# A hybrid attention/S5/SSD/PEER block in fp32 on one core: the first projections in plain fp32 instead of split halves

## The chip, the cores and the metric

One Trainium2 chip; the program runs on one of its cores. A core has TensorE (matrix products into PSUM), VectorE, ScalarE, GpSimd (called POOL in the profile), SyncE, which here issues the plain DMAs, and 16 DMA engines. The metric is the device time of one launch in microseconds.

## The reference

Two layers of the same block over 256 tokens of width 1024, in fp32. Cut to the part around the change:

```python
for i in range(DEPTH):                                   # DEPTH = 2
    hn = rmsnorm(x, norm_mix[i])
    proj = hn @ w_in[i]                                  # 1024 x 6672
    q, k, v, s5_u, ssd_z, ssd_xbc, ssd_dt, gates = _split_in_proj(proj)
    branch_a = sliding_window_attention(q, k, v, attn_sinks[i]) @ w_attn_out[i]
    ys5 = gelu(s5_mixer(s5_u, ...))                      # complex linear recurrence over time
    branch_b = (ys5 @ s5_glu_a[i]) * sigmoid(ys5 @ s5_glu_b[i])
    branch_c = ssd_mixer(ssd_z, ssd_xbc, ssd_dt, ...) @ w_ssd_out[i]   # starts with a causal convolution
    g = sigmoid(gates.reshape(b, l, 3, D_MODEL))
    x = x + (g[:, :, 0] * branch_a + g[:, :, 1] * branch_b + g[:, :, 2] * branch_c) @ w_o[i]
    x = x + memory_cross_attention(...)
    x = x + peer_ffn(rmsnorm(x, norm_ffn[i]), ...)       # 8 heads, 16 of 16384 experts each, per token
return rmsnorm(x, norm_final)
```

The widths behind the change: u 512, q 512, k 128, v 128, the convolution's channels xbc 1280.

## The kernel before

**Stages.** Each layer has a mixer part (the projections, attention, S5, SSD, the merge, the cross attention) and an expert part, in which 512 indirect DMAs in both layers together gather expert rows. Five engines run programs of their own, written out by hand, each in a fixed order; semaphores tie them together.

**Weights.** All weights of a layer's mixer part lie in DRAM as 88 units of 128 x 1024 values. They come through `ring`, four slots in SBUF; unit n lies in slot n % 4. Units 0 to 3 are the memory's keys and values, 4 to 23 (`U_UQKVX`) hold u (4 to 7), q (8 to 11), k (12), v (13) and xbc (14 to 23), one tile of 128 output channels over all 1024 inputs each; then come z (24 to 31), the gates and the rest. SyncE (line 293) refills slot n % 4 with unit n + 4.

**Split products.** TensorE multiplies fp32 values as two rounded parts. ScalarE rounds a unit into `w_hi` (type fp32r, `weights_hi`, line 849), POOL subtracts it from the unit into `w_lo` (`weights_lo`, line 350), and `product` (line 387) adds three matmuls: hi by hi, hi by lo, lo by hi. The left or right side from the tokens is split alike: `norm_hi` (line 807, ScalarE) rounds the transposed and scaled input from PSUM into `h_hi`, `norm_T` (line 1127, VectorE) writes the rest into `h_lo`. `unit(n)` (line 409) waits for both parts and hands them to the product; `columns_T` (line 440) multiplies two units with all 256 tokens, 8 products of 128x128 by 128x256 per unit; `rows_N` has the tokens as the stationary side.

**Order around the change.** TensorE: the 16 transposes of the normalised input (line 402), u (line 542), eight transposes of the S5 input matrices (they wait for POOL's `frames_ready`), the first half of q (line 577), the S5 products of chunk 0 (`s5_inputs(0)`, line 561), the second half of q, the S5 products of chunk 1, k and v, the attention scores (lines 590 and 595), then S5 outputs and inputs mixed with xbc, and z (line 608). ScalarE: the square root, two units' roundings (line 866), `norm_hi` (867), two more (868), the angles and sines of S5 (`turns`, line 871, and `trig`), the copies of the projections out of PSUM (`evac`, line 858), each with the roundings of units to come ahead of it. VectorE: the normalisation (line 1112), `norm_T` (1332), the fractions of the angles (line 1336), small S5 coefficients, and then four chunks of S5 (lines 1425 to 1446: rotations, the scans of line 1435, rotations back), attention scores after the second chunk, the softmax division and the convolution after the fourth. POOL: the subtractions, with the building of the S5 matrices between.

**zs** is a buffer of 128 x 2048 that z is written to later; the memory and the expert queries use it in the other parts.

Of the kernel before, what the change touches and what calls it, by code (L numbers as in the profile page):

```python
# [90 lines left out]
def build(nc, depth, x_d, mem_d, units_d, wq_d, par_d, const_d, gffn_d, gfin_d, table_d, memT_d, out_d):  # L91
    ctx = ExitStack()
    with ctx:
# [71 lines left out]
        scx, pTx = cut(arena, 1024, TT, XH, SEQ), cut(arena, 3072, TT, XH, TT * P)  # L165

        memT = cut(zs[:, :, :].rearrange("p a b -> p (a b)"), 0, KT, SEQ)
        wq = zs[:, :, :].rearrange("p a b -> p (a b)").rearrange("p (k c) -> p k c", k=TT)
# [56 lines left out]
        xn_ready = sig("xn_ready", 8, 2)  # L225
        xT_full, hi_made, hT_ready = sig("xT_full", 16, 4), sig("hi_made", 16, 4), sig("hT_ready", 16, 4)

        tile_done = sig("tile_done", 7)
        hi_ready, lo_ready, unit_used = sig("hi_ready", UNITS), sig("lo_ready", UNITS), sig("unit_used", UNITS)
        proj_free = [sig("proj_free0", (JOBS + 1) // 2), sig("proj_free1", JOBS // 2)]  # L230
# [47 lines left out]
        def _(sp):  # L278
# [11 lines left out]
            with sp.Fori(0, depth) as L:  # L290
                for n in range(UNITS):

                    sp.wait_ge(lo_ready.sem, lo_ready.at(L, n + 1))
                    sp.dma_start(ring[:, n % RING, :], units_d[L * UNITS + (n + RING)]).then_inc(
                        unit_in[n % RING].sem, 16)
                    if n == U_SSD:

                        sp.wait_ge(xn_ready.sem, xn_ready.at(L, 4))
                        sp.dma_start(gnat, gffn_d[L].partition_broadcast(P)).then_inc(gnat_in.sem, 16)
                        sp.dma_start(wq, wq_d[L * PH].rearrange("p (k c) -> p k c", k=TT)).then_inc(wq_in.sem, 16)  # L300
# [21 lines left out]
        def _(pool):  # L322
# [26 lines left out]
            with pool.Fori(0, depth) as L:  # L349
                def weights_lo(n0, n1):  # L350

                    for n in range(n0, n1):
                        pool.wait_ge(hi_ready.sem, hi_ready.at(L, n + 1))
                        nc.gpsimd.tensor_tensor(w_lo[:, n % RING, :], ring[:, n % RING, :],  # L354
                                                w_hi[:, n % RING, :].bitcast(F32), ALU.subtract).then_inc(lo_ready.sem, 1)


                weights_lo(4, 6)

# [3 lines left out]
                nc.gpsimd.memset(arena[:, 0:2048], 0.0)  # L363
                weights_lo(6, 8)
                pool.wait_ge(bb_ready.sem, bb_ready.at(L, 1))
# [4 lines left out]
                pool.drain()  # L370
                weights_lo(8, 10)
                pool.drain()
                into_tiles(Cr, pr("cre"), 1.0)
                into_tiles(Ci, pr("cim"), -1.0).then_inc(frames_ready.sem, 1)
                pool.drain()
                weights_lo(10, UNITS)
                gathers(L, 0, True)
# [5 lines left out]
        def _(pe):  # L383
# [25 lines left out]
            def unit(n):  # L409

                pe.wait_ge(lo_ready.sem, at(lo_ready, n + 1))
                return w_hi[:, n % RING, :], w_lo[:, n % RING, :]
# [12 lines left out]

            hT, bT = (h_hi, h_lo), (b_hi, b_lo)
            ALLP = slice(None)

            def tile_T(out, w, i, kts, src, k0=0, ready=None):

                for kt in range(kts):
                    if ready is not None and kt % 4 == 0:

                        pe.wait_ge(hT_ready.sem, at(hT_ready, ready + kt // 2 + 2))
                    q = (i * kts + kt) * P
                    m = product(out, both(w, ALLP, slice(q, q + P)), both(src, ALLP, k0 + kt, ALLP),
                                kt == 0, kt == kts - 1)
# [55 lines left out]
            def peer_query(L, h, half, first=False):  # L493
# [3 lines left out]
                for kt in range(KT):  # L497
                    if first and half == 0 and kt % 4 == 0:
                        pe.wait_ge(hT_ready.sem, hT_ready.at(L, 14 + kt // 2))
                    q = slice(kt * SEQ + half * P, kt * SEQ + (half + 1) * P)  # L500
# [36 lines left out]
            with pe.Fori(0, depth) as L:  # L537
# [3 lines left out]
                for n in range(2):  # L541
                    columns_T(J_U + n, U_UQKVX + 2 * n, hT, ready=0 if n == 0 else None)

# [32 lines left out]

                columns_T(J_Q, U_UQKVX + 4, hT)
                s5_inputs(0)
                columns_T(J_Q + 1, U_UQKVX + 6, hT)
                s5_inputs(1)  # L580
                out = job(J_KV)
                tile_T(out[:, 0:SEQ], unit(U_UQKVX + 8), 0, KT, hT).then_inc(unit_used.sem, 1)
                rows_N(lambda tt: out[:, SEQ + tt * P:SEQ + (tt + 1) * P], U_UQKVX + 9, 1, KT, P, hT)

# [15 lines left out]
                for n in range(2):  # L600
                    columns_T(J_X + n, U_UQKVX + 10 + 2 * n, hT)
                s5_outputs(1)
                for n in range(2, 4):
                    columns_T(J_X + n, U_UQKVX + 10 + 2 * n, hT)
                s5_inputs(3)
                columns_T(J_X + 4, U_UQKVX + 18, hT)

                rows_N(lambda tt: job(J_Z + tt), U_Z, 4, 2, HALF, hT,
                       lambda v, tt: s5_outputs(2) if (v, tt) == (1, 0) else None)
# [119 lines left out]
                for i in range(4):  # L729
                    columns_T(J_SSD + i, U_SSD + 2 * i, hT, ready=4 if i == 0 else None)  # L730
                def merged(v, tt):
# [7 lines left out]
                transposes(lambda k: xn_ready.at(L, 4 + k), xT_full)  # L739
                columns_T(J_XQ, U_XQ, hT, ready=8)  # L740
                out_of(J_XQ)
# [43 lines left out]
        def _(act):  # L785
# [60 lines left out]
            with act.Fori(0, depth) as L:  # L846
                made = [RING]

                def weights_hi(upto):

                    for n in range(made[0], min(upto, UNITS)):
                        act.wait_ge(unit_in[n % RING].sem, unit_in[n % RING].at(L, 16 * (n // RING + 1)))
# [11 lines left out]

                norm_root(ms_ready.at(L, 1), 1)
                weights_hi(6)
                norm_hi(lambda k: xT_full.at(L, k), pr("g_mix"))
                weights_hi(2 * RING)
                A(wdt[:, :, 0, :], pr("wdt").rearrange("p (k c) -> p k c", k=KT), ACT.Copy).then_inc(wdt_rounded.sem, 1)

# [213 lines left out]
        def _(dve):  # L1084
# [245 lines left out]
            with dve.Fori(0, depth) as L:  # L1330
                norm_rows(x, root_ready.at(L, 1))
                norm_T(lambda k: hi_made.at(L, k), pr("g_mix"))
                def fractions(c):
# [435 lines left out]
```

## Time and profile before

| | us |
|---|---|
| median of 3 runs (2295.76 to 2297.96) | 2296.53 |
| the profiled execution | 2298.88 |
| its span, first to last instruction | 2297.1 |
| TensorE busy (matmuls) | 1819.5 |
| VectorE busy | 1644.1 |
| ScalarE busy | 1050.2 |
| POOL busy | 1046.5 |

The profile is of one execution. A busy time is the sum over the whole span, so it mixes parts with different limits: in the expert parts the DMA engines are full, in the mixer parts (about 34 to 490 us and 1157 to 1610 us) they are not. The granted clock of TensorE is a share of full speed, where 0.5 is 1.2 GHz and 1.0 is 2.4 GHz; a value between is a mean over a stretch with both. A timeline row merges instructions of one line that follow each other without a gap, with their count behind x.

### The profile page before, as it was taken

The numbers are of one execution on the slowest core, as the hardware profiler recorded it, in microseconds if no ns is written. First come the engines' busy times: TensorE is split into PE (matmuls) and PEld (weight loads), VectorE is DVE, ScalarE is ACT, GpSimd is POOL, SyncE is SP. The second block draws the span as 40 slices with busy tenths as digits, with TensorE's granted clock in tenths as the row PEclk, the third lists the DMA queues.
The fourth block names the chain that finished last, engine by engine and source line by source line (L and its number), as shares of the span: only waits on it lengthen the run. The fifth ranks groups of instructions, "written<-read, shape, count | busy, mean of one in ns | idle before, by whom it ended". The sixth has DMA issues, their size and how long they took to land.

```text
span 2297.1 us, 28810 instructions
## 1 busy us (share of the span) xinstructions
PE 1819.5 (79%) x7858; PEld 1142.3 (50%) x7858; DVE 1644.1 (72%) x3217; ACT 1050.2 (46%) x2457; POOL 1046.5 (46%) x702
## 2 busy tenths in 40 slices
PE   5857999657888888787976679985687887887778
PEld 5745888533443344342465568975343442443324
DVE  5899357568777777867759974565778778777785
ACT  6543644425444454444463455433344444444343
POOL 2542767234444344443453437660444444444442
PEclk9778999879999999999987889987899999999999
DMA  5231445269999999999922214450999999999997
GB/s 188 94 99 55 147 131 178 77 255 421 421 422 422 422 422 422 422 422 419 387 85 83 92 65 150 146 172 28 390 421 422 422 422 422 422 422 422 421 389 273
DMA packets 104314, 660.14 MB, mean 287 GB/s; under 512 B 11536, under 2 KB 11536, under 8 KB 36240
## 3 DMA queue, kind: packets, MB, share of 16 engines
q0 software_dynamic: 73728, 536.90, 56.4%
q1 hardware_dynamic: 30480, 121.95, 15.6%
q8 instruction: 51, 0.84, 0.1%
q14 instruction: 55, 0.45, 0.1%
HBM read 656.71 MB, written 2.10 MB: 287 GB/s over the span
## 4 chain that ended last, share of the span: by engine, by line
PE 32%; DMA 20%; DVE 17%; issue 15%; POOL 6%; ACT 4%; DVEq 3%; ACTq 1%; POOLq 1%; SPq 0%
DMA arena<-in_table,idx 20%; PE psum L523 15%; POOL w_lo L354 5%; PE psum L390 5%; PE psum L391 5%; PE psum L392 5%; DVE psum L1289 4%; POOL arena L335 1%; ACTq L1028 1%; ACT gates L1041 1%; DVEq L1292 1%; ACT L1036 1%; PE psum L402 1%; DVE arena L1573 1%; DVE b_hi L1123 1%
## 5 line engine op out<-in xcount | busy, mean ns | idle before, releaser
L523 PE MATMUL psum<-arena,gates 128*128 128x512 f32 x2048 | 1004.2, 639 | 264.9 <-ACT gates L1041 264.4
L335 POOL DMA_INDIRECT arena<-in_table,idx x512 | 590.8, 1154 | 842.4 <-PE psum L523 644.3
L1289 DVE CUSTOM_DVE_ANT_0 psum<-arena,xn 128x1024 f32<-128x1024 f32 x512 | 631.5, 1233 | 275.6 <-DMA arena<-in_table,idx 239.4
L523 PEld LDWEIGHTS psum<-arena,gates 128*128 128x128 f32 x2048 | 390.8, 201 | 844.1 <-ACT gates L1041 465.2
L354 POOL TENSOR_TENSOR w_lo<-ring,w_hi 128x1024 fp32r<-128x1024 f32 x168 | 444.8, 2668 | 366.4 <-ACT w_hi L855 365.4
L1036 ACT ACTIVATE small<-small 128x1 f32<-128x1 f32 x512 | 102.8, 201 | 552.5 <-DVE small L1289 552.0
L390 PE MATMUL psum<-h_hi,w_hi 128*128 128x256 f32 x1104 | 336.5, 305 | 17.8 <-POOL w_lo L354 12.5
L391 PE MATMUL psum<-h_lo,w_hi 128*128 128x256 f32 x1104 | 320.3, 290 | 0.0
L392 PE MATMUL psum<-h_hi,w_lo 128*128 128x256 f32 x1104 | 319.7, 290 | 0.0
L855 ACT ACTIVATE w_hi<-ring 128x1024 fp32r<-128x1024 f32 x168 | 175.2, 1062 | 193.1 <-PE psum L392 182.5
L390 PEld LDWEIGHTS psum<-h_hi,w_hi 128*128 128x128 f32 x1104 | 220.2, 200 | 34.1 <-POOL w_lo L354 13.9
L391 PEld LDWEIGHTS psum<-h_lo,w_hi 128*128 128x128 f32 x1104 | 220.4, 200 | 7.2 <-issue 7.2
L1041 ACT ACTIVATE gates<-const,small 128x128 f32<-128x128 f32 x512 | 205.6, 402 | 39.9 <-PE psum L523 4.8
L392 PEld LDWEIGHTS psum<-h_hi,w_lo 128*128 128x128 f32 x1104 | 220.0, 199 | 0.0
L1038 ACT ACTIVATE small<-small 128x1 f32<-128x1 f32 x512 | 150.7, 294 | 35.8 <-issue 0.7
L1435 DVE TENSOR_TENSOR_SCAN arena<-small,arena 128x256 f32<-128x256 f32 x64 | 80.6, 1328 | 0.6
L390 PE MATMUL psum<-b_hi,w_hi 128*128 128x256 f32 x240 | 71.2, 297 | 6.0 <-DVE w_lo L1167 4.5
L402 PE MATMUL psum<-const,xn 128*128 128x128 f32 x144 | 32.0, 406 | 51.9 <-DVE xn L1112 42.2
L573 PE MATMUL psum<-xn,arena 128*32 128x256 f32 x128 | 15.5, 634 | 71.7 <-DVE xn L1446 47.2
L1289 DVE DVE_READ_ACCUMULATOR2_ANT small<- 128x1 f32 x512 | 72.2, 141 | 0.0
L391 PE MATMUL psum<-b_lo,w_hi 128*128 128x256 f32 x240 | 69.1, 288 | 0.0
L392 PE MATMUL psum<-b_hi,w_lo 128*128 128x256 f32 x240 | 68.9, 287 | 0.0
(296 smaller groups left out, 2214.0 us busy)
## 6 DMA issues: line engine op xcount, KB each, us to landing
ring<-in_units SPq DMA_DIRECT2D x180, 512.0 KB, 3.4
zs<-in_wq SPq DMA_DIRECT2D x16, 1024.0 KB, 8.9
arena<-in_table,idx POOLq DMA_INDIRECT x512, 12.6
par<-in_par SPq DMA_DIRECT2D x3, 799.0 KB, 8.4
zs<-memT_scratch SPq DMA_DIRECT2D x2, 1024.0 KB, 9.0
arena<-in_mem SPq DMA_DIRECT2D x1, 1024.0 KB, 6.8
x<-in_x SPq DMA_DIRECT2D x1, 1024.0 KB, 8.9
memT_scratch<-arena SPq DMA_DIRECT2D x1, 1024.0 KB, 4.8
```

Source lines behind the costliest of these rows:

```text
L335: pool.indirect_dma_start(out=rows[:, k % SLOTS, :], out_offset=None, in_=table_d, in_offset=bass.IndirectOffsetOnAxis(ap=idx[:, tt, k:k + ...
L354: nc.gpsimd.tensor_tensor(w_lo[:, n % RING, :], ring[:, n % RING, :], w_hi[:, n % RING, :].bitcast(F32), ALU.subtract).then_inc(lo_ready.s ...
L390: nc.tensor.matmul(out, a[0], b[0], start=start, stop=False)
L391: nc.tensor.matmul(out, a[0], b[1], start=False, stop=False)
L392: return nc.tensor.matmul(out, a[1], b[0], start=False, stop=stop)
L523: m = nc.tensor.matmul(M[2 * tt + half][:, :], diag[:, k % 4, :], rows[:, k % SLOTS, D + half * HALF:D + (half + 1) * HALF], start=(first ...
L855: A(w_hi[:, n % RING, :], ring[:, n % RING, :], ACT.Copy).then_inc(hi_ready.sem, 1)
L1036: A(act_gelu[:, k:k + 1], act_dot[:, k:k + 1], ACT.Gelu_apprx_tanh)
L1038: A(act_w[:, k:k + 1], act_gelu[:, k:k + 1], ACT.Copy, scale=gcur[:, tt, k:k + 1])
L1041: A(diag[:, k % 4, :], ident, ACT.Copy, scale=act_w[:, k:k + 1]).then_inc(diag_ready.sem, 1)
L1289: V.tensor_tensor_reduce(out=junk, in0=rows[:, s, 0:D], in1=xn[:, tt, :], scale=1.0, scalar=0.0, op0=ALU.mult, op1=ALU.add, accum_out=act_ ...
L1435: V.tensor_tensor_scan(v[:, b, :], mag[:, 4 * c + b:4 * c + b + 1].to_broadcast([P, SEQ]), v[:, b, :], 0.0, ALU.mult, ALU.add)
```

## The change

Units 4 to 23 are no longer split. TensorE waits for the unit's DMA and multiplies it from `ring` in plain fp32, one matmul per product instead of three. The input is written by `norm_hi` in fp32 into `hT32`, a view of `zs`, which is free there; TensorE waits for ScalarE's write alone. The later projections (z, the gates) still need the split input: ScalarE rounds `hT32` into `h_hi` in one instruction after the copies of u, VectorE subtracts it into `h_lo` after its second fractions, and TensorE waits for that ahead of z. VectorE's `norm_T` of the first normalisation, ScalarE's roundings and POOL's subtractions of units 4 to 23 go. SyncE refills the slot of such a unit when TensorE has used it (it waited for the subtraction before). The semaphores' counts follow.

```diff
+WHOLE = range(U_UQKVX, U_Z)
+SPLIT = UNITS - len(WHOLE)
+def split_no(n):
+    return n if n < WHOLE[0] else n - len(WHOLE)
...
+        hT32 = zs[:, :, :].rearrange('p a b -> p (a b)').rearrange('p (k t) -> p k t', k=KT)
...
+        h_rounded, h_split = sig("h_rounded", 1), sig("h_split", 1)
...
@@ SyncE
-                    sp.wait_ge(lo_ready.sem, lo_ready.at(L, n + 1))
+                    if n in WHOLE:
+                        sp.wait_ge(unit_used.sem, unit_used.at(L, n + 1))
+                    else:
+                        sp.wait_ge(lo_ready.sem, lo_ready.at(L, split_no(n) + 1))
...
@@ POOL
-                weights_lo(4, 6)
                 pool.wait_ge(par_in.sem, par_in.at(L, 16))
...
                 nc.gpsimd.memset(arena[:, 0:2048], 0.0)
-                weights_lo(6, 8)
...
-                weights_lo(8, 10)
-                pool.drain()
                 into_tiles(Cr, pr("cre"), 1.0)
...
-                weights_lo(10, UNITS)
+                weights_lo(WHOLE[-1] + 1, UNITS)
...
@@ TensorE
+                if len(a) == 1:
+                    return nc.tensor.matmul(out, a[0], b[0], start=start, stop=stop)
                 nc.tensor.matmul(out, a[0], b[0], start=start, stop=False)
...
-                pe.wait_ge(lo_ready.sem, at(lo_ready, n + 1))
+                if n in WHOLE:
+                    pe.wait_ge(unit_in[n % RING].sem, at(unit_in[n % RING], 16 * (n // RING + 1)))
+                    return (ring[:, n % RING, :],)
+                pe.wait_ge(lo_ready.sem, at(lo_ready, split_no(n) + 1))
...
-            hT, bT = (h_hi, h_lo), (b_hi, b_lo)
+            hT, bT, wT = (h_hi, h_lo), (b_hi, b_lo), (hT32,)
...
-                        pe.wait_ge(hT_ready.sem, at(hT_ready, ready + kt // 2 + 2))
+                        made = hi_made if src is wT else hT_ready
+                        pe.wait_ge(made.sem, at(made, ready + kt // 2 + 2))
...
-                    columns_T(J_U + n, U_UQKVX + 2 * n, hT, ready=0 if n == 0 else None)
+                    columns_T(J_U + n, U_UQKVX + 2 * n, wT, ready=0 if n == 0 else None)
...
-                columns_T(J_Q, U_UQKVX + 4, hT)
+                columns_T(J_Q, U_UQKVX + 4, wT)
...
+                pe.wait_ge(h_split.sem, h_split.at(L, 1))
                 rows_N(lambda tt: job(J_Z + tt), U_Z, 4, 2, HALF, hT,
...
@@ ScalarE
-                    for n in range(made[0], min(upto, UNITS)):
+                    for n in range(max(made[0], WHOLE[-1] + 1), min(upto, UNITS)):
...
-                weights_hi(6)
-                norm_hi(lambda k: xT_full.at(L, k), pr("g_mix"))
-                weights_hi(2 * RING)
+                norm_hi(lambda k: xT_full.at(L, k), pr("g_mix"), hT32)
...
                 evac(J_U + 1, uT[:, 2:4, :])
+                A(h_hi[:, :, :], hT32, ACT.Copy).then_inc(h_rounded.sem, 1)
                 turns(1)
...
@@ VectorE
                 norm_rows(x, root_ready.at(L, 1))
-                norm_T(lambda k: hi_made.at(L, k), pr("g_mix"))
...
                 fractions(1)
+                dve.wait_ge(h_rounded.sem, h_rounded.at(L, 1))
+                TTn(h_lo[:, :, :], hT32, h_hi[:, :, :].bitcast(F32), ALU.subtract).then_inc(h_split.sem, 1)
```

## Rows read from the trace of the kernel before

**Rows 1.** Busy time by stretch: PE, PEld, DVE, ACT, POOL, granted clock, DMA share, GB/s

```profile
68.70:228.60 159.90, 110.60 (x720) 93.82 (x721) 155.45 (x174) 69.02 (x113) 66.78 (x24) 0.79 0.26 83
```

**Rows 2.** Waits of VectorE: total us, times, longest (34:236, then 1157:1366 us)

```profile
DVE arena L1425 <- PE psum L561: 5.3, 1, 5.3
...
DVE arena L1425 <- PE psum L561: 8.2, 1, 8.2
```

**Rows 3.** Timeline of VectorE, layer 0, S5 chunks 0 and 1: start us, us, instruction

```profile
74.60 3.40 DVE L1431 TENSOR_TENSOR arena<-arena 128x1024 f32<-128x1024 f32 x1
78.07 11.05 DVE L1435 TENSOR_TENSOR_SCAN arena<-small,arena 128x256 f32<-128x256 f32 x8
89.19 1.23 DVE L1440 TENSOR_TENSOR xn<-arena 128x1024 f32<-128x1024 f32 x1
...
105.06 9.10 DVE L1435 TENSOR_TENSOR_SCAN arena<-small,arena 128x256 f32<-128x256 f32 x8
...
114.62 2.83 DVE L1440 TENSOR_TENSOR xn<-arena 128x1024 f32<-128x1024 f32 x1
117.37 3.38 DVE L1441 TENSOR_TENSOR arena<-arena 128x1024 f32<-128x1024 f32 x1
120.67 3.36 DVE L1442 TENSOR_TENSOR xn<-arena 128x1024 f32<-128x1024 f32 x1
```

**Rows 4.** Timeline of POOL, layer 0: three groups of weight subtractions

```profile
73.52 12.13 POOL L354 TENSOR_TENSOR w_lo<-ring,w_hi 128x1024 fp32r<-128x1024 f32 x4 [1.10 <-ACT w_hi L855]
...
113.68 9.27 POOL L354 TENSOR_TENSOR w_lo<-ring,w_hi 128x1024 fp32r<-128x1024 f32 x3 [0.65 <-ACT w_hi L855]
...
153.47 12.65 POOL L354 TENSOR_TENSOR w_lo<-ring,w_hi 128x1024 fp32r<-128x1024 f32 x4 [1.12 <-ACT w_hi L855]
```

**Rows 5.** Timeline of TensorE, layer 1: attention scores on plain fp32 data

```profile
1215.71 3.81 PE L595 MATMUL psum<-arena 64*128 64x256 f32 x16
```

**Rows 6.** Chain of work that ended last, expert part: start us, us, engine, line

```profile
501.38 0.12 PE psum L392
501.50 3.44 PE psum L523 x8
```

**Rows 7.** Timeline, layer 0: ScalarE's input writes, VectorE's first S5 instruction

```profile
38.41 4.23 ACT L819 ACTIVATE h_hi<-psum,par 128x128 fp32r<-128x128 f32 x16
...
68.74 1.23 DVE L1425 TENSOR_TENSOR arena<-psum,arena 128x1024 f32<-128x1024 f32 x1 [5.32 <-PE psum L561]
```

**Rows 8.** Busy time by stretch, as in rows 1: clock is third from the end

```profile
41.00:46.00 5.00, 4.16 (x22) 3.86 (x23) 2.80 (x11) 4.92 (x13) 5.00 (x3) 0.69 0.61 210
...
88.00:92.00 4.00, 4.00 (x13) 2.84 (x11) 3.93 (x5) 1.79 (x3) 0.00 (x0) 0.50 0.13 50
...
1168.00:1173.00 5.00, 5.00 (x26) 5.00 (x26) 1.61 (x7) 4.85 (x10) 3.52 (x2) 0.53 0.00 0
```

**Rows 9.** Timeline, layer 0: steps of ScalarE, and a 128x2048 instruction of VectorE

```profile
56.19 1.99 ACT L855 ACTIVATE w_hi<-ring 128x1024 fp32r<-128x1024 f32 x2
58.08 0.58 ACT L863 ACTIVATE uT<-psum 128x512 f32<-128x512 f32 x1
58.74 1.71 ACT L874 ACTIVATE arena<-const,small 128x256 f32<-128x256 f32 x4
60.52 1.06 ACT L876 ACTIVATE arena<-arena 128x1024 f32<-128x1024 f32 x1
...
197.96 2.29 DVE L1411 TENSOR_TENSOR gates<-gates,small 128x2048 f32<-128x2048 f32 x1 [0.37 <-issue]
```

**Rows 10.** Timeline, layer 1: normalisation, its first transposes, first S5 instruction

```profile
1160.40 3.63 DVE L1112 TENSOR_SCALAR xn<-x,small 128x1024 f32<-128x1024 f32 x2
...
1161.33 1.11 PE L402 MATMUL psum<-const,xn 128*128 128x128 f32 x4 [7.21 <-DVE xn L1112]
...
1197.86 1.23 DVE L1425 TENSOR_TENSOR arena<-psum,arena 128x1024 f32<-128x1024 f32 x1 [8.22 <-PE psum L561]
```

**Rows 11.** DMA issues: engine, count, KB each, median us from issue to landing

```profile
ring<-in_units SPq DMA_DIRECT2D x180, 512.0 KB, 3.4
```

More of the change, by code:

```diff
@@ L225, in build @@
         xn_ready = sig("xn_ready", 8, 2)
-        xT_full, hi_made, hT_ready = sig("xT_full", 16, 4), sig("hi_made", 16, 4), sig("hT_ready", 16, 4)
+        xT_full, hi_made, hT_ready = sig("xT_full", 16, 4), sig("hi_made", 16, 4), sig("hT_ready", 12, 4)
         tile_done = sig("tile_done", 7)
-        hi_ready, lo_ready, unit_used = sig("hi_ready", UNITS), sig("lo_ready", UNITS), sig("unit_used", UNITS)
+        hi_ready, lo_ready, unit_used = sig("hi_ready", SPLIT), sig("lo_ready", SPLIT), sig("unit_used", UNITS)
         proj_free = [sig("proj_free0", (JOBS + 1) // 2), sig("proj_free1", JOBS // 2)]
@@ L352, in weights_lo @@
                     for n in range(n0, n1):
-                        pool.wait_ge(hi_ready.sem, hi_ready.at(L, n + 1))
+                        pool.wait_ge(hi_ready.sem, hi_ready.at(L, split_no(n) + 1))
                         nc.gpsimd.tensor_tensor(w_lo[:, n % RING, :], ring[:, n % RING, :],
                                                 w_hi[:, n % RING, :].bitcast(F32), ALU.subtract).then_inc(lo_ready.sem, 1)
-                weights_lo(4, 6)
                 pool.wait_ge(par_in.sem, par_in.at(L, 16))
@@ L498, in peer_query @@
                     if first and half == 0 and kt % 4 == 0:
-                        pe.wait_ge(hT_ready.sem, hT_ready.at(L, 14 + kt // 2))
+                        pe.wait_ge(hT_ready.sem, hT_ready.at(L, 10 + kt // 2))
                     q = slice(kt * SEQ + half * P, kt * SEQ + (half + 1) * P)
@@ L575, in s5_outputs @@
                     m.then_inc(y_full.sem, 1)
-                columns_T(J_Q, U_UQKVX + 4, hT)
+                columns_T(J_Q, U_UQKVX + 4, wT)
                 s5_inputs(0)
-                columns_T(J_Q + 1, U_UQKVX + 6, hT)
+                columns_T(J_Q + 1, U_UQKVX + 6, wT)
                 s5_inputs(1)
                 out = job(J_KV)
-                tile_T(out[:, 0:SEQ], unit(U_UQKVX + 8), 0, KT, hT).then_inc(unit_used.sem, 1)
-                rows_N(lambda tt: out[:, SEQ + tt * P:SEQ + (tt + 1) * P], U_UQKVX + 9, 1, KT, P, hT)
+                tile_T(out[:, 0:SEQ], unit(U_UQKVX + 8), 0, KT, wT).then_inc(unit_used.sem, 1)
+                rows_N(lambda tt: out[:, SEQ + tt * P:SEQ + (tt + 1) * P], U_UQKVX + 9, 1, KT, P, wT)
                 for j in (J_Q, J_Q + 1, J_KV):
@@ L600, in _ @@
                 for n in range(2):
-                    columns_T(J_X + n, U_UQKVX + 10 + 2 * n, hT)
+                    columns_T(J_X + n, U_UQKVX + 10 + 2 * n, wT)
                 s5_outputs(1)
                 for n in range(2, 4):
-                    columns_T(J_X + n, U_UQKVX + 10 + 2 * n, hT)
+                    columns_T(J_X + n, U_UQKVX + 10 + 2 * n, wT)
                 s5_inputs(3)
-                columns_T(J_X + 4, U_UQKVX + 18, hT)
+                columns_T(J_X + 4, U_UQKVX + 18, wT)
+                pe.wait_ge(h_split.sem, h_split.at(L, 1))
                 rows_N(lambda tt: job(J_Z + tt), U_Z, 4, 2, HALF, hT,
@@ L729, in _ @@
                 for i in range(4):
-                    columns_T(J_SSD + i, U_SSD + 2 * i, hT, ready=4 if i == 0 else None)
+                    columns_T(J_SSD + i, U_SSD + 2 * i, hT, ready=0 if i == 0 else None)
                 def merged(v, tt):
@@ L739, in _ @@
                 transposes(lambda k: xn_ready.at(L, 4 + k), xT_full)
-                columns_T(J_XQ, U_XQ, hT, ready=8)
+                columns_T(J_XQ, U_XQ, hT, ready=4)
                 out_of(J_XQ)
```

## The prediction, made before the changed kernel ran

> **What bounds the kernel now.** I read the waits of VectorE first, then each engine's busy time in the stretch the change touches, then the timelines of VectorE, GpSimd (POOL) and TensorE in it, and the chain of waits for the price of single matmuls. The change touches the mixer part of each of the two layers, about 34 to 230 us and 1157 to 1360 us; the expert part after it is not edited.
>
> From the first S5 chunk on, VectorE does not stop: it is busy 155.45 of 159.90 us while TensorE is busy 110.60 and POOL 66.78 [rows 1]. Its one wait for TensorE in either mixer part lies at the start of that stretch: 5.3 us in layer 0 and 8.2 in layer 1, in front of line 1425, for the first S5 products (line 561) [rows 2]. So two things set the time here: when line 1425 first starts (the head), and how long VectorE's own list takes after it (the run). The projections themselves lie on the path only in the head: u (units 4 to 7, line 542) and the first half of q (units 8 and 9, line 577), because the S5 products come behind them in TensorE's order.
>
> The run has slow instructions in it. Line 1440 on 128x1024 takes 1.23 us, but in the next chunk lines 1440 to 1442 take 2.83, 3.38 and 3.36; line 1431 takes 3.40; eight scans of line 1435 take 11.05 in one chunk and 9.10 in the next [rows 3]. POOL's weight subtractions (line 354) run exactly beside the slow ones: four from 73.52 to 85.65 us, three from 113.68 to 122.95, four from 153.47 to 166.12 [rows 4]. When POOL rests the same instructions are fast. I read this as POOL holding VectorE up.
>
> **What the change does to the run.** Units 4 to 23 lose their rounding on ScalarE and their subtraction on POOL, 20 of each per layer. On their own engines these are worth nothing. But the subtractions at 73.52 are those of units 13 to 16 and at 113.68 those of units 19 to 21 (counted along POOL's list), so both go. Given back per layer: line 1431, 3.40-1.23 = 2.17; the scans, 11.05-9.10 = 1.95; lines 1440 to 1442, 9.57-3.69 = 5.88 [rows 3]: 10.0 us. Layer 1 repeats these five rows from 1203.7 us on, so 20.0 in all. The group at 153.47 is units 25 to 28, which stay split, and its trigger (ScalarE's exponentials) keeps its place behind VectorE; I leave that delay in. Bounds: 0, if POOL is not the cause, and, if the delay of that last group goes too, another 4 x 5.88/3 = 7.8 per layer.
>
> **What it does to the head.** The price of one fp32 product is on the trace in other shapes. A matmul on plain fp32 data is recorded as two: line 595 issues 8 per layer and shows 16 [rows 5]. Eight records of line 523, 512 columns each, take 3.44 us in the chain, 0.43 each, so 0.215 at 256 columns, if the time goes with columns, and 0.43 per product; a split product is three records of 0.12, 0.36 [rows 6]. The other end is line 595, 16 records of 256 columns in 3.81 us [rows 5], 0.48 per product, with a wait for a bank in it. I take 0.43, the denser row.
>
> The Trainium skill, page "FP8 and Floating Point Precision", section "TensorE Precision Notes", speaks against the change here: true fp32 goes through the array in four passes. Against three passes of 0.12 us that is an estimate of 0.48 per product, and the sum below would be 25.3 instead of 30.1. The chain's row decides for 0.43.
>
> Layer 0. ScalarE writes the normalised input from 38.41 us on, 16 pieces in 4.23 [rows 7]. TensorE no longer needs VectorE's low part, only the first eight pieces: start 40.5. The u projection is 4 units x 8 products x 0.43 = 13.8. In 41 to 46 us the granted clock was 0.69 [rows 8]: some 3.1 us at the lower level (1.2 GHz), which costs 1.6 more. End of u: 55.9. Behind it ScalarE copies u out (0.58), rounds the whole input, now one instruction as long as two units' roundings (1.99), and computes the next turns (1.71 and 1.06); VectorE takes the fractions (1.23 by rows 3) and then subtracts the rounded input, 128x2048, 2.29 us [rows 9]. With some 0.4 of gaps that is 9.3. TensorE meanwhile does transposes, 16 products of q (6.9) and the S5 products, about as long. Line 1425 starts at 65.2 instead of 68.74 [rows 7]: 3.5 us.
>
> Layer 1. Here POOL's first subtractions also hit the normalisation: line 1112 takes 3.63 us for two instructions, and the 16 transposes are broken in two [rows 10]. With POOL quiet they run on from 1161.33 at 1.11 per four, to 1165.8, and u starts behind them. The clock was 0.53 in 1168 to 1173 [rows 8], 4.7 us at the lower level, 2.4 us lost. End of u: 1165.8+13.8+2.4 = 1182.0; plus 9.3, line 1425 at 1191.3 instead of 1197.86 [rows 10]: 6.6 us. A late POOL (the S5 frames) could cost up to 2 of this.
>
> **What is covered.** The other 14 units per layer cost TensorE 8 x 0.07 = 0.56 us more each, 7.8 per layer; VectorE's run hides them, as TensorE is idle for 49 of 159.9 us [rows 1]. Without that cover they would cost 7.8 per layer. VectorE's 16 low-part instructions go, but it waits for ScalarE at that place, so nothing is gained; the one subtraction that replaces them is already in the 9.3. SyncE now refills a slot after the multiplication instead of after the subtraction: with 3.4 us from issue to landing [rows 11] and three other units of 3.4 us each between, free. TensorE's new wait ahead of z (line 608) is for the subtraction made in the head, two S5 chunks earlier: free. If it came late, z and all behind it on TensorE would wait.
>
> **The sum.** 20.0 + 3.5 + 6.6 = 30.1 us. The profiled execution took 2298.88 us, 1.78 above its span of 2297.1 and 2.35 above the median of 2296.53. 2298.88-30.1 = 2268.8; at the median 2266.4.
>
> **Rivals.**
> Lower clock in the head (slower). If TensorE stays at 1.2 GHz on fp32 data through u and q, a product costs 0.86, and the 48 products of the head cost 20.6 us more per layer. Of this 2.0 a layer (1.6 and 2.4) are counted already, some 5 products. It outweighs the gain of 15.1 a layer once 35 more run at the lower level, that is from 40 of 48 on. With all 48 the time is 2 x (20.6-2.0-15.1) = 7.0 above that of before: 2303.5, and more if a later chunk of S5 then waits for TensorE. For it: the clock was 0.50 in 88 to 92 us, while TensorE was busy on line 595, plain fp32 on 64 rows [rows 8]. Against: line 523 on 128 rows ran at 0.43 per record, the upper level (2.4 GHz) [rows 6]. 0.08.
>
> The head gives nothing (fp32 price, rounding and subtraction eat it): only the run's 20.0, 2276.5. For it: three engines' steps end within a microsecond of one another. 0.14.
>
> The later delay goes too: ScalarE and TensorE reach units 25 to 28 at another point of VectorE's list, and the four subtractions from 153.47 [rows 4] strike nothing. Another 2 x 7.8: 2250.8. Against: ScalarE gets to their rounding through exponentials that wait for VectorE, so they move with it. 0.10.
>
> The change doesn't do what it says: the slow rows of VectorE have another cause than POOL and stay, only the head's 10.1 comes: 2286.4. Against: each slow row has POOL beside it [rows 3, 4]. 0.04. If the head gives nothing either, it is 2296.5, no change: 0.04.
>
> **How the numbers follow.** My forecast, 2266.4 with 2258 to 2274 of its own, gets 0.60. The range reaches to the later-delay case, half of which lies under it, and past the head case: 2250 to 2282. It leaves out the slower rival (0.08), the last pair (0.08) and some 0.05 under the lower end. About 0.2% (4.6 us) is what a measurement of this kernel can tell from no change. Faster: 0.60+0.14+0.10+0.04 = 0.88; same 0.04; slower 0.08.
>
> **What would show it.** After the change: lines 1431 and 1440 to 1442 of chunks 0 and 1 at 1.2 us and the first scans at 9.1 per eight (run right); chunk 2 still slow (later delay stays); pairs of records at 0.215 us each for units 4 to 23 (price right); line 1425 first at about 65 and 1191 less what layer 0 gave back, some 1178 (head right). Slow rows with POOL idle, or a granted clock near 0.5 through u and q, would make it wrong.

## The result and the profile after

The changed kernel takes 2238.58 us (median of 4 runs, 2231.6 to 2242.2), the kernel before it, run beside it, 2296.67 us: a ratio of 0.9743, 95% interval 0.9716 to 0.977. That is 58.1 us, where 30.1 were predicted; the time lies below the range. The profiled execution took 2231.6 us (span 2229.8), the fastest of the four, so its rows sum to more than the medians show: the spans differ by 67.3 us.

Line numbers move with the edit: 1112 is now 1125, 1425 is 1439, 1431 is 1445, the scans' 1435 is 1449, 1440 to 1446 are 1454 to 1460, POOL's subtraction 354 is 366, and the fp32 product has line 398.

Part 1 of the page, after:

```profile
PE 1820.2 (82%) x7522; PEld 1123.7 (50%) x7522; DVE 1586.2 (71%) x3187; ACT 1013.8 (45%) x2419; POOL 950.2 (43%) x662
```

TensorE is as busy as before; VectorE has lost 57.9 us of busy time, most of those 67.3, with only 30 instructions fewer. Most of what went is time in which VectorE's instructions ran slowly. The timeline of VectorE in layer 0, S5 chunks 0 and 1 (answers to rows 3 and 7; start us, us, instruction):

```profile
61.50 2.28 DVE L1395 TENSOR_TENSOR h_lo<-zs,h_hi 128x2048 fp32r<-128x2048 f32 x1
63.98 1.22 DVE L1439 TENSOR_TENSOR arena<-psum,arena 128x1024 f32<-128x1024 f32 x1 [0.19 <-PE psum L574]
...
69.83 1.22 DVE L1445 TENSOR_TENSOR arena<-arena 128x1024 f32<-128x1024 f32 x1
71.12 4.76 DVE L1449 TENSOR_TENSOR_SCAN arena<-small,arena 128x256 f32<-128x256 f32 x8
...
91.47 4.77 DVE L1449 TENSOR_TENSOR_SCAN arena<-small,arena 128x256 f32<-128x256 f32 x8
...
96.70 1.23 DVE L1454 TENSOR_TENSOR xn<-arena 128x1024 f32<-128x1024 f32 x1
...
98.98 1.22 DVE L1456 TENSOR_TENSOR xn<-arena 128x1024 f32<-128x1024 f32 x1
```

Line 1445 and lines 1454 to 1456 are at 1.22, as predicted. The scans are not at the predicted 9.1 but at 4.77 per eight: the 9.10 of [rows 3], taken as their quiet price, was itself a struck one.

POOL's timeline of layer 0 (answers to rows 4): nothing between 56 and 124 us, then units 24 to 31.

```profile
124.90 2.81 POOL L366 TENSOR_TENSOR w_lo<-ring,w_hi 128x1024 fp32r<-128x1024 f32 x1 [69.38 <-ACT w_hi L869]
130.35 12.82 POOL L366 TENSOR_TENSOR w_lo<-ring,w_hi 128x1024 fp32r<-128x1024 f32 x4 [2.65 <-ACT w_hi L869]
147.68 5.47 POOL L366 TENSOR_TENSOR w_lo<-ring,w_hi 128x1024 fp32r<-128x1024 f32 x2 [4.51 <-ACT w_hi L869]
154.08 2.39 POOL L366 TENSOR_TENSOR w_lo<-ring,w_hi 128x1024 fp32r<-128x1024 f32 x1 [0.93 <-ACT w_hi L869]
```

And VectorE beside those eight, chunks 2 and 3:

```profile
120.78 4.77 DVE L1449 TENSOR_TENSOR_SCAN arena<-small,arena 128x256 f32<-128x256 f32 x8
...
126.02 2.77 DVE L1454 TENSOR_TENSOR xn<-arena 128x1024 f32<-128x1024 f32 x1
...
130.98 3.39 DVE L1457 TENSOR_TENSOR arena<-arena 128x1024 f32<-128x1024 f32 x1
134.45 3.22 DVE L1459 TENSOR_TENSOR xn<-xn,arena 128x1024 f32<-128x1024 f32 x1
137.59 3.35 DVE L1460 TENSOR_TENSOR xn<-xn,arena 128x1024 f32<-128x1024 f32 x1
...
148.25 11.10 DVE L1449 TENSOR_TENSOR_SCAN arena<-small,arena 128x256 f32<-128x256 f32 x8
```

Here the pattern can be counted. One subtraction from 124.90 and four from 130.35, and lines 1454, 1457, 1459 and 1460 are slow (the last subtraction falls on the PSUM instructions that follow); three from 147.68, and the scans cost 11.10 - 4.77 = 6.33, three times 2.1. Each POOL subtraction strikes one VectorE instruction, for about 2.15 us, if one with two inputs in SBUF is running. Instructions that read PSUM are not struck, and the kernel before shows that too: [rows 7]'s line 1425 took 1.23 with POOL at work beside it, and so did the two after it (1.22 and 1.21; timelines of POOL and VectorE, layer 0, before):

```profile
67.66 4.77 POOL L354 TENSOR_TENSOR w_lo<-ring,w_hi 128x1024 fp32r<-128x1024 f32 x2
...
69.88 1.22 DVE L1426 TENSOR_TENSOR arena<-psum,arena 128x1024 f32<-128x1024 f32 x1
```

The scans of the kernel before, all 64 in one group (busy us, mean ns), then the same group after:

```profile
L1435 DVE TENSOR_TENSOR_SCAN arena<-small,arena 128x256 f32<-128x256 f32 x64 | 80.6, 1328 | 0.6
```

```profile
L1449 DVE TENSOR_TENSOR_SCAN arena<-small,arena 128x256 f32<-128x256 f32 x64 | 53.0, 900 | 0.6
```

In the kernel before the four groups of eight in layer 0 took 11.05 and 9.10 [rows 3], 9.02 and 11.11: no group was quiet, so no row of eight scans showed the quiet price (VectorE's timeline before, chunks 2 and 3):

```profile
145.05 9.02 DVE L1435 TENSOR_TENSOR_SCAN arena<-small,arena 128x256 f32<-128x256 f32 x8
...
176.94 11.11 DVE L1435 TENSOR_TENSOR_SCAN arena<-small,arena 128x256 f32<-128x256 f32 x8
```

Where the time went, in the profiled executions: layer 0's head, from line 1112 or 1125 to the first S5 instruction, 31.85 to 27.63 us, and it began 0.54 earlier: 4.8. VectorE's run from there to its end, the start of line 1511 or 1525, 159.7 to 135.8: 23.9. Layer 1's head 37.46 to 32.09: 5.4. Its run 160.0 to 138.6: 21.4. Together 55.4. The other 11.9 of the 67.3 us by which the spans differ come after VectorE's runs: 11.3 of them still in the mixer parts, up to VectorE's line 1237 or 1250 in the choice of experts, and only some 0.7 in the expert parts. The largest single piece is a wait of VectorE for TensorE in the merge, ahead of line 1602, now 1616 (the groups' last numbers are its idle time):

```profile
L1602 DVE TENSOR_TENSOR x<-x,psum 128x512 f32<-128x512 f32 x16 | 10.8, 683 | 39.7 <-PE psum L392 39.7
```

```profile
L1616 DVE TENSOR_TENSOR x<-x,psum 128x512 f32<-128x512 f32 x16 | 10.8, 683 | 33.1 <-PE psum L401 33.1
```

The first wait of each layer makes the whole difference: 9.07 and 9.31 us before, 5.14 and 6.66 after. Ahead of that stretch TensorE had been idle, for 4.39 us before and 3.42 after in layer 0; before, it then ran at a granted clock of 0.50 for 5.4 us, after at 1.00.

### The profile page after: what moved, and what is told of

Same layout as the page of the kernel before. It is cut to its first block, busy times and chain, and to the rows that moved or that the text cites. A ratio compares the mean times of both kernels' runs of the same rounds, so it can differ in the third digit from the quotient of the medians.

```text
span 2229.8 us, 28042 instructions
## 1 busy us (share of the span) xinstructions
PE 1820.2 (82%) x7522; PEld 1123.7 (50%) x7522; DVE 1586.2 (71%) x3187; ACT 1013.8 (45%) x2419; POOL 950.2 (43%) x662
## 3 DMA queue, kind: packets, MB, share of 16 engines
q0 software_dynamic: 73728, 536.90, 58.1%
## 4 chain that ended last, share of the span: by engine, by line
PE 32%; DMA 24%; issue 16%; DVE 16%; POOL 4%; ACT 4%; DVEq 3%; POOLq 1%; ACTq 0%; SPq 0%
DMA arena<-in_table,idx 23%; PE psum L536 14%; PE psum L399 5%; PE psum L401 5%; PE psum L400 5%; DVE psum L1302 5%; POOL w_lo L366 3%; POOL arena L347 1%; ACT gates L1054 1%; DVEq L1305 1%; PE psum L411 1%; DVE xn L1106 1%; PE psum L709 1%; ACT small L1051 1%; DVE b_hi L1136 1%
## 5 line engine op out<-in xcount | busy, mean ns | idle before, releaser
L366 POOL TENSOR_TENSOR w_lo<-ring,w_hi 128x1024 fp32r<-128x1024 f32 x128 | 338.6, 2666 | 340.1 <-ACT w_hi L869 340.1
L399 PE MATMUL psum<-h_hi,w_hi 128*128 128x256 f32 x800 | 240.3, 300 | 7.3 <-DVE h_lo L1152 3.8
L400 PE MATMUL psum<-h_lo,w_hi 128*128 128x256 f32 x800 | 226.4, 283 | 0.0
L401 PE MATMUL psum<-h_hi,w_lo 128*128 128x256 f32 x800 | 226.4, 283 | 0.0
L869 ACT ACTIVATE w_hi<-ring 128x1024 fp32r<-128x1024 f32 x128 | 134.1, 1064 | 134.8 <-PE psum L401 117.2
L399 PEld LDWEIGHTS psum<-h_hi,w_hi 128*128 128x128 f32 x800 | 153.5, 192 | 16.7 <-issue 7.2
L400 PEld LDWEIGHTS psum<-h_lo,w_hi 128*128 128x128 f32 x800 | 153.5, 192 | 7.2 <-issue 7.2
L401 PEld LDWEIGHTS psum<-h_hi,w_lo 128*128 128x128 f32 x800 | 153.3, 192 | 0.0
L398 PE MATMUL psum<-zs,ring 128*128 128x256 f32 x608 | 139.0, 389 | 0.1
L398 PEld LDWEIGHTS psum<-zs,ring 128*128 128x128 f32 x608 | 117.5, 195 | 20.6 <-issue 3.8
```

Source lines behind the costliest of these rows:

```text
L398: return nc.tensor.matmul(out, a[0], b[0], start=start, stop=stop)
L869: A(w_hi[:, n % RING, :], ring[:, n % RING, :], ACT.Copy).then_inc(hi_ready.sem, 1)
```

## Experiments

The theory after the result: POOL's subtractions strike VectorE, one instruction each, and this alone makes nearly all of the gain. The rivals: the gain comes from plain fp32 itself (shorter waits for TensorE, ScalarE freed), or the scans are faster for another reason.

**The changed kernel again**, as the measure for the others.

> The changed kernel again, for its spread and as the reference of the runs beside it. All theories: 2232 to 2242 us, as its first runs. Its profile is to show the same count of slow VectorE instructions in S5 chunks 0 to 3 as the first profile (7 in layer 0, 8 in layer 1, each about 2.2 us above its quick form).

2237.06 us (2234.93 to 2244.43), ratio 0.9747 (0.9727 to 0.9768) to the kernel before, which took 2298.17 beside this run and the next three; the rows are those of after, with the scans at 4.77, 4.76, 4.77 and 11.21.

**POOL's work put back, with no use.** POOL subtracts constants into the slots in which it had subtracted the weights, for 18 of the 20 units (8 and 9 are left out); the products stay plain fp32.

```diff
+                def idle_lo(n0, n1):
+                    for n in range(n0, n1):
+                        pool.wait_ge(unit_in[n % RING].sem, ...)
+                        pool.wait_ge(unit_used.sem, unit_used.at(L, n - RING + 1))
+                        nc.gpsimd.tensor_tensor(w_lo[:, n % RING, :], par[:, 0:UNIT], par[:, 256:256 + UNIT],
+                                                ALU.subtract)
+                        pool.drain()
...
+                idle_lo(4, 8)
...
+                idle_lo(10, 24)
```

> The changed kernel, with POOL subtracting two halves of the parameter buffer into a free slot for each of units 4 to 23, when the unit has landed and the slot is free; nobody waits for it and nobody reads the result. Theory (each POOL subtraction beside VectorE's S5 run strikes one VectorE instruction with two inputs in SBUF and costs it some 2.16 us): of the 14 subtractions per layer that fall into the run, 8 to 12 strike, 17 to 26 us per layer, 2274 to 2290 us, and scans of line 1449 above 9 us per eight in chunks 0 and 1. Rival (the time came back because the split products, the roundings on ScalarE or VectorE's low part went): 2232 to 2242, scans at 4.8.

2284.01 us (2282.02 to 2285.8), ratio 0.9944 (0.9927 to 0.996). Of the 61 us that the changed kernel gains beside it, 47 are gone again. Timelines of POOL and of VectorE in layer 0:

```profile
74.69 2.90 POOL L375 TENSOR_TENSOR w_lo<-par 128x1024 fp32r<-128x1024 f32 x1 [1.54 <-DMA ring<-in_units]
78.02 2.35 POOL L375 TENSOR_TENSOR w_lo<-par 128x1024 fp32r<-128x1024 f32 x1 [0.42 <-DMA ring<-in_units]
83.58 2.38 POOL L375 TENSOR_TENSOR w_lo<-par 128x1024 fp32r<-128x1024 f32 x1 [3.22 <-DMA ring<-in_units]
86.33 2.35 POOL L375 TENSOR_TENSOR w_lo<-par 128x1024 fp32r<-128x1024 f32 x1 [0.36 <-DMA ring<-in_units]
```

```profile
75.45 11.06 DVE L1460 TENSOR_TENSOR_SCAN arena<-small,arena 128x256 f32<-128x256 f32 x8
86.59 3.17 DVE L1465 TENSOR_TENSOR xn<-arena 128x1024 f32<-128x1024 f32 x1
...
104.04 4.77 DVE L1460 TENSOR_TENSOR_SCAN arena<-small,arena 128x256 f32<-128x256 f32 x8
```

Three subtractions over the scans, three strikes (11.06), the fourth on the instruction behind them; where POOL rests, 4.77. VectorE's runs, from the first S5 instruction to line 1497 by the changed kernel's numbers, are 20.9 and 17.3 us longer than in e0_after. Part of the 47 us is not strikes in the runs but the heads: the idle work also delays the S5 frames on POOL, and the heads are 3.8 and 2.9 us longer; layer 0's first S5 instruction comes at 68.25 where e0 has 63.19.

**POOL's work taken away from the kernel before.** For units 4 to 23 POOL only raises its signal, and their low parts are stale data; split products, roundings and order stay.

```diff
                         pool.wait_ge(hi_ready.sem, hi_ready.at(L, n + 1))
+                        if n < U_Z:
+                            nc.gpsimd.sem_inc(lo_ready.sem, 1)
+                            continue
```

> The kernel before, in which POOL passes on the signal for units 4 to 23 without subtracting: the low parts of those weights are left out (TensorE multiplies stale ones), all three matmuls per product, ScalarE's roundings and VectorE's low part of the input stay. Theory (POOL's subtractions cost VectorE 11 struck instructions in layer 0 and 10 in layer 1): 45 us less from the run and about 5 from the heads, 2247 us (2240 to 2254), with scans of chunks 0 and 1 at 4.8 us per eight. Rival (plain fp32 itself, or ScalarE's roundings, gave the time): 2285 or more, since those stay.

2247.0 us (2245.14 to 2248.17), ratio 0.9779 (0.9762 to 0.9795). Without any plain fp32 product 51 of the 61 us are there. Its first S5 instruction is at 63.66, its first two groups of scans at 4.77. So some 10 us are left for plain fp32 and all that goes with it (the roundings, VectorE's low part, the order), and the rest is that POOL is quiet. In the traces 4.2 of the 10 lie in the merge's wait, 8.11 and 9.23 us here against 6.56 and 6.59 in e0_after, which differs between executions of one kernel too. The two edits, one from either end, agree on POOL.

**The same treatment for z.** If strikes are the cost, units 24 to 31 should go too. z's products then read the input in `zs` until their end, so the first half of z waits in a free part of `gates` and one ScalarE copy brings it over.

```diff
-WHOLE = range(U_UQKVX, U_Z)
+WHOLE = range(U_UQKVX, U_GAB)
...
-                evac(J_Z, zs[:, 0, 0:HALF], ACT.Silu)
-                evac(J_Z + 1, zs[:, 1, 0:HALF], ACT.Silu)
+                evac(J_Z, z0[:, 0, :], ACT.Silu)
+                evac(J_Z + 1, z0[:, 1, :], ACT.Silu)
...
+                A(zs[:, :, 0:HALF], z0, ACT.Copy)
+                act.drain()
```

> The changed kernel with z's units (24 to 31) in plain fp32 too; the first half of z goes to a free part of the score buffer until the input's buffer is free, which costs ScalarE one more copy of 1.1 us per layer. Theory (strikes): the 7 and 8 struck instructions left in chunks 2 and 3 go, 32 us less, some 2.5 us back for the copy: 2208 us (2202 to 2216). Rival (TensorE binds: a z product of 512 columns costs 0.86 instead of 0.69 us, 32 of them per layer, 5.6 us, and chunk 3 waits for the S5 outputs between them): 2220 to 2238. Third case (the slow scans of chunk 3 have another cause): 2221, with eight scans of chunk 3 still at 11 us.

2206.36 us (2205.7 to 2209.21), ratio 0.9605 (0.9589 to 0.9621): some 31 us better than the changed kernel, for 7 strikes in layer 0 and 8 in layer 1, with whatever plain fp32 in z's own products adds or costs. The scans' group, and chunk 3's scans, which had cost 11.10:

```profile
L1452 DVE TENSOR_TENSOR_SCAN arena<-small,arena 128x256 f32<-128x256 f32 x64 | 38.1, 669 | 0.6
```

```profile
139.81 4.77 DVE L1452 TENSOR_TENSOR_SCAN arena<-small,arena 128x256 f32<-128x256 f32 x8
```

**Which GpSimd instructions strike.** Three kernels vary the idle work of e1_pool_back; the first two carry the wait on a subtraction of 8 columns. Writing without reading:

```diff
-                        nc.gpsimd.tensor_tensor(w_lo[:, n % RING, :], par[:, 0:UNIT], par[:, 256:256 + UNIT],
-                                                ALU.subtract)
+                        nc.gpsimd.tensor_tensor(w_lo[:, n % RING, 0:8], par[:, 0:8], par[:, 256:264], ALU.subtract)
+                        pool.drain()
+                        nc.gpsimd.memset(w_lo[:, n % RING, :].bitcast(F32), 0.0)
```

> As e1_pool_back, but GpSimd's idle work on the 18 units of a layer is a memset of the slot (it writes 128x1024 numbers and reads none; a subtraction of 8 columns in front of it carries the wait). Its results are not used. Theory (only a GpSimd instruction that reads SBUF blocks VectorE): the scans of the first three chunks stay at 4.77 us per eight, and the time is that of the changed kernel, 2237 us (2231 to 2246). Rival (any GpSimd instruction blocks, for its own duration): some 10.5 strikes a layer of about 0.9 to 1.8 us, 2256 to 2275 us.

2233.69 us (2230.45 to 2237.42), ratio 0.9729 (0.9712 to 0.9745), beside the changed kernel's 0.9747 (0.9727 to 0.9768): no cost. A memset beside the scans, and the scans:

```profile
70.08 0.67 POOL L375 TENSOR_TENSOR w_lo<-par 128x8 fp32r<-128x8 f32 x1 [3.16 <-DMA ring<-in_units]
70.87 0.95 POOL L377 MEMSET w_lo<- 128x1024 f32 x1
```

```profile
70.06 4.76 DVE L1461 TENSOR_TENSOR_SCAN arena<-small,arena 128x256 f32<-128x256 f32 x8
```

The memset keeps its 0.95 and the scans their 4.76. The small subtraction, 0.20 when alone, takes 0.67: here POOL is the one held up.

One input read, by the same kernel with a multiplication in place of the memset:

```diff
-                        nc.gpsimd.memset(w_lo[:, n % RING, :].bitcast(F32), 0.0)
+                        nc.gpsimd.tensor_scalar(w_lo[:, n % RING, :], par[:, 0:UNIT], 1.0, 0.0, ALU.mult, ALU.add)
```

> As e5_write_only, with a multiplication of one input by a constant in place of the memset (it reads 128x1024 numbers once and writes them). Its results are not used. Theory (reading is what blocks, for as long as the GpSimd instruction lasts): 10 or 11 strikes a layer of about its own duration, 1.0 to 1.8 us by the frames' rows (four of 64x256 in 1.79 us): 2258 to 2275 us. Rival (only a GpSimd instruction with two inputs blocks): 2237 us (2231 to 2246).

2248.87 us (2245.89 to 2250.18), ratio 0.9791 (0.9775 to 0.9807): 15.2 us over e5_write_only, between the two expectations. Timelines of POOL and of VectorE:

```profile
80.95 1.83 POOL L377 TENSOR_SCALAR w_lo<-par 128x1024 fp32r<-128x1024 f32 x1 [0.16 <-issue]
```

```profile
70.80 6.36 DVE L1461 TENSOR_TENSOR_SCAN arena<-small,arena 128x256 f32<-128x256 f32 x8
...
81.94 1.90 DVE L1471 TENSOR_TENSOR xn<-xn,arena 128x1024 f32<-128x1024 f32 x1
```

Reading one input is enough to strike, against the rival; the price was set too high. Line 1471 loses 0.67 and the scans 1.59 in two strikes, less than the multiplication's own 1.05 us, and the multiplication itself grew to 1.83 where VectorE held it first.

Half the size, twice as often:

```diff
-                        nc.gpsimd.tensor_tensor(w_lo[:, n % RING, :], par[:, 0:UNIT], par[:, 256:256 + UNIT],
-                                                ALU.subtract)
+                        for a in (0, UNIT // 2):
+                            nc.gpsimd.tensor_tensor(w_lo[:, n % RING, a:a + UNIT // 2], par[:, a:a + UNIT // 2],
+                                                    par[:, 256 + a:256 + a + UNIT // 2], ALU.subtract)
```

> As e1_pool_back, with each idle subtraction of 1024 columns done as two of 512. Its results are not used. Theory (a struck VectorE instruction is held for as long as the GpSimd instruction beside it lasts): twice the strikes at half the price, 2284 us (2274 to 2294). Rival (a strike costs 2.16 us whatever its size): some 20 strikes a layer instead of 10, 2329 us (2315 to 2340).

2288.36 us (2285.06 to 2290.74), ratio 0.9956 (0.994 to 0.9973), not told apart from the whole ones (0.9944). POOL's two pairs of halves from 84.70, and VectorE beside them:

```profile
84.70 4.22 POOL L376 TENSOR_TENSOR w_lo<-par 128x512 fp32r<-128x512 f32 x2 [2.13 <-DMA ring<-in_units]
89.14 4.19 POOL L376 TENSOR_TENSOR w_lo<-par 128x512 fp32r<-128x512 f32 x2 [0.22 <-issue]
```

```profile
85.50 2.30 DVE L1467 TENSOR_TENSOR arena<-arena 128x1024 f32<-128x1024 f32 x1
87.72 2.28 DVE L1468 TENSOR_TENSOR xn<-arena 128x1024 f32<-128x1024 f32 x1
...
92.27 2.13 DVE L1471 TENSOR_TENSOR xn<-xn,arena 128x1024 f32<-128x1024 f32 x1
```

Four halves, four strikes (one of them on line 1469, 2.28), 0.9 to 1.08 us each instead of 2.15: the price goes with the length of POOL's instruction.

**What holds layer 1's head.** There VectorE still waits for TensorE, 4.68 us in after, though u is done. POOL's frames start late (timelines of VectorE, POOL and TensorE, after):

```profile
1130.78 14.41 PE L398 MATMUL psum<-zs,ring 128*128 128x256 f32 x64
...
1141.68 0.42 DVE L1388 TENSOR_TENSOR arena<-arena 128x256 f32<-128x256 f32 x1
...
1146.08 1.79 POOL L356 TENSOR_SCALAR arena<-arena 64x256 f32<-64x256 f32 x4 [16.11 <-issue]
...
1147.92 1.97 PE L560 MATMUL psum<-const,arena 128*128 128x128 f32 x8 [2.73 <-POOL arena L356]
```

What POOL waits for is ready at 1142.1; it starts 4 us later, while in layer 0 it starts at once. One thing lies between: a drain, the first since the gathers of the expert part. It was moved to where POOL has time, first in the kernel with z whole, then alone:

```diff
                 nc.gpsimd.memset(arena[:, 0:2048], 0.0)
+                pool.drain()
                 pool.wait_ge(bb_ready.sem, bb_ready.at(L, 1))
                 nc.gpsimd.sem_inc(gather_go.sem, 1)
-                pool.drain()
```

> The kernel with z whole (2206.4), with GpSimd's drain of line 377 moved from behind the wait for bb_ready to the place right behind its memset. Theory: in layer 1 the first drain after the gathers takes some 4 us, whichever wait it follows; behind the memset these 4 us lie beside VectorE's work, the frames start within 0.5 us of bb_ready and the kernel takes 2202 us (2199 to 2205). Rival: the 4 us belong to the first instruction of the frames (its code, or its slot in the queue), and nothing moves: 2206 us (2204 to 2209).

2202.67 us (2196.79 to 2205.94), ratio 0.9584 (0.9565 to 0.9603). POOL's frames in layer 1 now follow what they wait for at once:

```profile
1132.32 0.43 DVE L1391 TENSOR_TENSOR arena<-arena 128x256 f32<-128x256 f32 x1
...
1133.03 1.80 POOL L357 TENSOR_SCALAR arena<-arena 64x256 f32<-64x256 f32 x4 [12.43 <-DVE arena L1391]
```

The idle time ahead of them falls from 16.13 us in e3_z_whole to 12.43. The mechanism is shown by the rows, the 3.7 us in the time are not: the two intervals overlap.

> The changed kernel with nothing but GpSimd's drain moved from behind the wait for bb_ready to the place right behind its memset. Theory: layer 1's first S5 instruction of VectorE (line 1439) no longer waits 4.7 us for TensorE, and comes 27.6 us after line 1125 as in layer 0, instead of 32.1: 4.5 us, 2232.5 us where the changed kernel beside it takes 2237. Rival: another step of the head is late next and takes up all but 2 us (in the kernel with z whole only 2.2 of VectorE's wait went): 2235 us.

> The changed kernel, unedited, beside e8_after_drain: 2237 us (2233 to 2241) by either theory, with VectorE waiting 4.6 to 4.7 us in layer 1 ahead of line 1439.

2233.15 us (2225.54 to 2237.15), ratio 0.9716 (0.9696 to 0.9737), with the drain moved, and 2235.4 us (2231.99 to 2241.3), ratio 0.9743 (0.9729 to 0.9757), without. Line 1439 follows line 1125 by 27.6 us in the one, as expected, and by 30.6 in the other, where 32.1 and a wait of 4.6 to 4.7 us were expected and the wait is 2.2. In these two traces the merge's wait in layer 0 goes the other way, 7.84 us with the drain moved and 5.10 without. The gain in the time is too small for these runs to settle; inconclusive in the time, clear in the trace.

The best kernel is then e4_drain_early at 2202.67 us, though only its step from the changed kernel, not the drain's part of it, is shown by the times.

## Why the prediction was wrong

**The cause was right.** POOL's subtractions hold VectorE up, and without them the slow instructions run at their quiet price: lines 1445 and 1454 to 1456 gave back 2.17 and 5.88 us per layer, as summed. Both experiments from opposite ends show it.

**The step that failed: "the scans, 11.05-9.10 = 1.95".** This term took 9.10 for the price of eight scans left alone. It was the price of eight with two strikes, and 11.05 that with three. The quiet price is 4.77, so chunks 0 and 1 gave back 6.29 + 4.33 = 10.6 us in layer 0, and the same in layer 1 (11.04 and 9.09 there): 8.7 us a layer more than the term. Chunk 2's scans, which the step did not count at all, gave back another 9.02 - 4.77 = 4.3 in layer 0 and 2.1 in layer 1, where one strike of a z unit stays (6.89). Run: 10.0 + 8.7 + 4.3 = 23.0 of the 23.9 measured in layer 0, 10.0 + 8.7 + 2.1 = 20.8 of 21.4 in layer 1. The scans' 23.8 us that the term left out are most of the 28.0 by which the median gain exceeds the forecast.

The rows to see it were there. [Rows 4] has three subtractions beside chunk 1, and the prediction spent them all on lines 1440 to 1442; two more lay beside the scans and were not read (POOL's timeline before):

```profile
106.16 2.38 POOL L354 TENSOR_TENSOR w_lo<-ring,w_hi 128x1024 fp32r<-128x1024 f32 x1 [20.50 <-ACT w_hi L855]
110.31 2.72 POOL L354 TENSOR_TENSOR w_lo<-ring,w_hi 128x1024 fp32r<-128x1024 f32 x1 [1.78 <-ACT w_hi L855]
```

The quiet price of one scan was there too, as the least and the median (ns) of all 64:

```profile
L1435 DVE TENSOR_TENSOR_SCAN arena<-small,arena x64: 655/664/2873, 78.1 to 1316.9; 128x256 f32<-128x256 f32 x64
```

Two strikes make 9.10 - 4.77 = 4.33. Counted so, chunks 0 to 3 have 4, 5, 6 and 3 strikes before, 18, of which 7 are left in layer 0 after: 11 x 2.15 = 23.7 us.

The Trainium skill, page "SBUF — State Buffer", section "Who interferes with whom", says that a VectorE instruction with two SBUF inputs contends with a GpSimd instruction that reads SBUF and not with one that only writes, and calls the ports that the two engines share an exclusive lock. The rows agree: subtraction 2.15 us per strike, multiplication of one input 0.67 to 0.8, memset nothing, and nothing where one of VectorE's two inputs is in PSUM.

**The later delay** was rightly left in: lines 1454, 1457, 1459 and 1460 of chunk 2 still cost 7.8 us together in layer 0, four strikes as before, though of units 24 to 27 now and not 25 to 28. That rival's time, 2250.8, came nearer than the forecast by luck, for another reason than its own.

**The head** was right in its sum, 4.8 + 5.4 = 10.2 against 10.1, and wrong in its parts, so the sum is luck. Of layer 0's 4.8, 0.54 come from ahead of the normalisation. Layer 1 would have given about 9.9 (27.6 us as in e8_after_drain, instead of 37.46), but 4.5 went again, where "up to 2" was allowed for a late POOL. Not all of this is the drain. In e9_after_again the frames start as late, 4.0 us after what they wait for, and the head is only 3.0 longer than 27.6. The rest is TensorE behind its wait for the frames: after, it waited 2.73 us and did the eight transposes of line 560 in 1.97 us at a granted clock of 0.50; in e9_after_again it waited 1.76 and did them in 1.09 at 1.00. And plain fp32 was not needed to shorten layer 0's head: without it, e2_no_sub's is 27.2 us long.

**The price of a product** was right: the 32 records of q in layer 0, at the upper level of the clock throughout, and those of u:

```profile
40.08 14.90 PE L398 MATMUL psum<-zs,ring 128*128 128x256 f32 x64
...
55.69 7.07 PE L398 MATMUL psum<-zs,ring 128*128 128x256 f32 x32
```

7.07/32 = 0.221 per record, 0.44 per product, where 0.43 was taken. The estimate of 0.48, by the four passes of the Trainium skill, page "FP8 and Floating Point Precision", section "TensorE Precision Notes", at 0.12 each, came out too high: the measurement decides for 0.44. u took 14.9, with 13.8 + 1.6 predicted, and layer 1's u 14.4, with the clock at its upper level from the start:

```profile
41.00:46.00 5.00, 5.00 (x23) 4.31 (x23) 0.77 (x1) 4.83 (x12) 0.00 (x0) 0.92 0.05 11
...
1131.00:1136.00 5.00, 4.93 (x23) 4.02 (x23) 0.08 (x1) 4.83 (x14) 0.00 (x0) 1.00 0.01 2
```

(busy time by stretch, columns as in rows 1). The granted clock rose from 0.69 to 0.92 in the first stretch [rows 8] and is 1.00 in the second, early in layer 1's u, so the slower rival, TensorE at 1.2 GHz through the head, is refuted.

**What was covered** stayed covered: TensorE is busy 110.99 of VectorE's run of 136.10 us, with 25 still idle, and VectorE's wait for TensorE is gone from layer 0 [rows 2]:

```profile
63.90:200.00 136.10, 110.99 (x600) 89.09 (x600) 131.88 (x174) 58.16 (x102) 31.58 (x11) 0.86 0.31 101
```

**Open** is what comes after VectorE's runs, 11.9 us between the two profiled executions and some 2.7 against the medians. More than half of it is the merge's wait, 6.6 us in the two layers, and that wait is not fixed in a kernel: in layer 0 of the changed one it takes 5.14, 6.56 and 5.10 us in the three executions traced (after, e0_after and e9_after_again). The kernel before has one trace, so whether the change shortens the wait is not shown. The changed kernel's runs also spread over some 10 us where those of before spread over 2 to 6; no experiment isolates the cause.

## What to carry to other kernels

Before a row is taken as an instruction's quiet price, look for one with the other engines at rest, or compare the least and the median with the mean of its group; a difference of two disturbed rows measures one disturbance, not all. Where GpSimd reads SBUF beside VectorE instructions with two SBUF inputs, count GpSimd's instructions one by one against VectorE's: each costs VectorE up to its own length. Work that is free on an idle engine can still be paid for by its neighbour, and here taking it away was worth more than what replaced it cost.

## What the runs showed of the hardware

- A strike has a price and a count: at most one per GpSimd instruction, 2.15 us beside a subtraction of 128x1024 (2.35 us alone), 0.9 to 1.08 beside one of half that, 0.67 to 0.8 beside a one-input multiplication (1.05 alone), none beside a memset (0.95). Scans are struck like the rest: one of 256 columns goes from 0.6 to some 2.8 us. Two tensors in SBUF are not the only case: the two instructions of line 1112 in layer 1, with one tensor and one factor per row, took 3.63 us beside a subtraction [rows 10] and take 1.42 in after.
- It works both ways: a subtraction of 8 columns on GpSimd, 0.20 us, took 0.67 and more when VectorE held on first.
- An fp32 matmul of 256 columns is recorded as two records of 0.221 us, 0.44 in all, against 0.36 for three rounded ones, both at a granted clock of 1.00.
- GpSimd's first drain after a long series of gathers takes some 3.7 us, and can be hidden by putting it where GpSimd waits anyway. What it waits for in that time the profile doesn't show.
